# Group norm of the RWKV heads per chunk, the output projection's left column half first, and the decode state update in 36 VectorE steps

**Profiler page.** How to read it: one execution, slowest core, us unless ns; L and a number is a source line. 1 busy time by engine, 2 the same in 40 slices (tenths; PEclk the granted TensorE clock), 3 DMA queues, 4 the chain that set the end, 5 groups by cost and what they waited for, 6 DMA issues and landing times.

```text
span 1222.5 us, 22353 instructions
## 1 busy us (share of the span) xinstructions
PE 1082.8 (89%) x9697; PEld 990.6 (81%) x9697; DVE 579.1 (47%) x960; ACT 383.1 (31%) x683; POOL 195.1 (16%) x263
## 2 busy tenths in 40 slices
PE   5898899685998969899885798999999999999696
PEld 4898798574665558788773797999999999999596
DVE  2748783775567653524427626333333332221542
ACT  3433253445245532111113125222222221111531
POOL 9796602520000010400220000000000000000000
PEclk9898999897678899758797798999999999999899
DMA  7341347520070010000000121233233222233021
GB/s 208 86 104 54 103 124 242 153 60 1 1 224 19 1 51 3 2 2 2 2 24 19 52 85 54 79 94 104 74 99 104 73 92 95 96 95 104 1 70 70
DMA packets 82326, 89.44 MB, mean 73 GB/s; under 512 B 13407, under 2 KB 77093, under 8 KB 80821
## 3 DMA queue, kind: packets, MB, share of 16 engines
q1 hardware_dynamic: 74832, 65.12, 17.8%
q0 software_dynamic: 5616, 16.38, 4.2%
q10 hardware_dynamic: 1780, 6.52, 1.4%
HBM read 78.72 MB, written 11.37 MB: 74 GB/s over the span
## 4 chain that ended last, share of the span: by engine, by line
PE 69%; DVE 15%; POOL 6%; issue 4%; ACT 3%; DMA 2%; POOLq 1%; ACTq 0%; SPq 0%; DVEq 0%
PE psum L810 40%; PE psum L843 3%; PE psum L758 3%; PE psum L1210 2%; PE psum L1256 2%; PE psum L1239 2%; PE psum L1264 2%; PE psum L1086 2%; PE psum L1125 1%; POOL arena L579 1%; DMA ring<-in_w_in 1%; PE psum L1078 1%; PE psum L789 1%; POOL XR L582 1%; PE psum L1304 1%
## 5 line engine op out<-in xcount | busy, mean ns | idle before, releaser
L810 PE MATMUL psum<-x_hi,w_hi 128*128 128x260 f32 x960 | 274.9, 286 | 12.0 <-DVE x_lo L1932 6.2
L810 PE MATMUL psum<-x_lo,w_hi 128*128 128x260 f32 x960 | 274.2, 286 | 0.0
L810 PE MATMUL psum<-x_hi,w_lo 128*128 128x260 f32 x960 | 273.1, 285 | 0.0
L810 PEld LDWEIGHTS psum<-x_hi,w_hi 128*128 128x128 f32 x960 | 182.9, 190 | 13.2 <-DVE x_lo L1932 6.6
L810 PEld LDWEIGHTS psum<-x_lo,w_hi 128*128 128x128 f32 x960 | 183.2, 191 | 0.1
L810 PEld LDWEIGHTS psum<-x_hi,w_lo 128*128 128x128 f32 x960 | 183.2, 191 | 0.0
L1925 DVE TENSOR_TENSOR w_lo<-ring,w_hi 128x2048 fp32r<-128x2048 f32 (+1 forms) x42 | 94.1, 2241 | 186.2 <-ACT w_hi L1451 186.2
L1451 ACT ACTIVATE w_hi<-ring 128x2048 fp32r<-128x2048 f32 (+1 forms) x42 | 78.4, 1868 | 119.4 <-PE psum L810 119.4
L758 PE MATMUL psum<-ident,arena 128*128 128x128 f32 (+3 forms) x368 | 65.3, 320 | 45.6 <-DMA arena<-in_x_sample 9.2
L758 PEld LDWEIGHTS psum<-ident,arena 128*128 128x128 f32 (+3 forms) x368 | 47.4, 162 | 69.1 <-issue 13.2
L810 PE MATMUL psum<-act_hi,w_hi 128*128 128x260 f32 x352 | 99.6, 283 | 0.0
(11 more groups left out here) (403 smaller groups left out, 2045.7 us busy)
## 6 DMA issues: line engine op xcount, KB each, us to landing
ring<-in_w_gate SPq DMA_DIRECT2D x11, 1024.0 KB, 5.4
ring<-in_w_up SPq DMA_DIRECT2D x11, 1024.0 KB, 5.3
ring<-in_w_down SPq DMA_DIRECT2D x8, 1024.0 KB, 5.0
ring<-in_w_in SPq DMA_DIRECT2D x14, 512.0 KB, 5.3
rwkv_factors<-arena ACTq DMA_DIRECT2D x4, 1024.0 KB, 8.8
ring<-in_cmp_w SPq DMA_DIRECT2D x4, 1024.0 KB, 6.6
arena<-rwkv_factors SPq DMA_DIRECT2D x4, 1024.0 KB, 8.0
ring<-in_w_ple_gate SPq DMA_DIRECT2D x4, 1024.0 KB, 4.9
```

Of the source, the lines that this page charges most:

```text
L810: mm(pss[h][:, 0:hi - lo], w[:, k, j * P:(j + 1) * P], x[:, k0 + k, lo:hi], start=(start and k == 0 and i == 0), stop=(stop and last))\
```

**Old kernel.**

- three executions, us: 1222.79, 1237.83, 1237.92 (median 1237.83)
- the profiled execution, us: 1224.42, span 1222.5
- PE busy: 1082.8 us (89% of the span)
- DVE busy: 579.1 us (47%)
- ACT busy: 383.1 us (31%)
- POOL busy: 195.1 us (16%)
- chain that ended last: PE 69%, DVE 15%, POOL 6%, issue 4%, ACT 3%, DMA 2%

**Reference program.**

```python
def step(S, inp):                       # RWKV: prompt over 512 tokens, samples over one
    r_t, w_t, k_t, v_t, a_t, b_t = inp
    sa = jnp.einsum('bhij,bhj->bhi', S, a_t)
    S = S * w_t[:, :, None, :] + sa[..., None] * b_t[:, :, None, :] + v_t[..., None] * k_t[:, :, None, :]
    return S, jnp.einsum('bhij,bhj->bhi', S, r_t)
mu = jnp.mean(y, axis=-1, keepdims=True)                  # per head, 64 values
var = jnp.mean(jnp.square(y - mu), axis=-1, keepdims=True)
y = ((y - mu) * lax.rsqrt(var + GN_EPS)).reshape(B, T, RW) * lp['ln_w'] + lp['ln_b']
y = (y + bonus.reshape(B, T, RW)) * gate
x = x + jnp.concatenate([o_nsa, o_rwkv], axis=-1) @ lp['w_out']
hf = rmsnorm(x, lp['norm_ffn'])
x = x + (jax.nn.silu(hf @ lp['w_gate']) * (hf @ lp['w_up'])) @ lp['w_down']
```

**Change tried.**

- The decode state update leaves GpSimd. VectorE does it in 4 quarters of 9 steps each (7 products or sums and 2 reductions of 128x512), two steps at a time between the levels, from chunk 0 on.
- The group norm is done per chunk of 128 tokens for all four feature tiles at once, and for the 8 decode columns apart, during the levels of the chunk that follows. One product with a centring matrix gives the centred values; ScalarE squares and copies them. Only chunk 3's group norm stands behind the last chunk. The bias `ln_b` is added to the bonus beforehand.
- The output projection sums in two parts, tiles 0 to 3 and tiles 4 to 7. Tiles 0 to 3 of the first column half are issued for its first output rows in and behind chunk 3, then tiles 4 to 7, then the second column half. The splitting of the first two weight chunks and of tiles 0 to 3 into high and low parts moves into the chunks.

```diff
-                Sh = S[:, h * 16:(h + 1) * 16, :]
-                eng.tensor_tensor(S2, Sh, over_rows(1), ALU.mult)\
-                    .then_inc(pl.done, pl.tick(f"sa_in{h}"))
-                eng.wait_ge(*at(f"sa_sum{h}"))
-                eng.tensor_tensor(Sh, Sh, over_rows(0), ALU.mult)\
-                    .then_inc(pl.done, pl.tick())
-                eng.tensor_tensor(S2, rows_of(sa, h), over_rows(2), ALU.mult)\
...
-                eng.tensor_tensor(S2, Sh, over_rows(4), ALU.mult)\
-                    .then_inc(pl.done, pl.tick(f"yd_in{h}"))
-                eng.wait_ge(*at(f"yd_sum{h}"))
-            eng.wait_ge(*pl.latest())
+            eng.wait_ge(*at("dstate_y3"))
...
+            def gn_means(c):
+
+                eng.wait_ge(*at(f"ye{c}"))
+                ps = open_(f"gm{c}")
+                mm(gn_bank(ps, c), centre, gn_y(c), start=True, stop=True)\
+                    .then_inc(pe.done, pe.tick(f"gm{c}"))
+
+            def gn_squares(c):
+
+                eng.wait_ge(*at(f"gsq{c}"))
+                ps = open_(f"gv{c}")
+                mm(gn_bank(ps, c), blk[:, :], gn_sq(c), start=True, stop=True)\
+                    .then_inc(pe.done, pe.tick(f"gv{c}"))
+
+            def gn_gates(c):
+
+                lo, n = GN_COLS[c]
+                ps = open_(f"gg{c}")
+                eng.wait_ge(*at("g2w"))
+                for f in range(4):
+                    mm(ps[:, f * n:(f + 1) * n], g2w[:, f * P:(f + 1) * P], XR[:, 13, 1 + lo:1 + lo + n], start=True, stop=True)\
+                        .then_inc(pe.done, pe.tick(*([f"gg{c}"] if f == 3 else ())))
+
...
+            def wo_first(m):
+
+                if m % 2 == 0:
+                    eng.wait_ge(*at(("lo", ("wo", m // 2))))
+                wo_banks[m] = {0: open_(f"wo{m}h0", 2 + m)}
+                dense(f"wo{m}", ("wo", m // 2), m % 2, o_hi0, x_lo, 4, 0, stop=False, pss=wo_banks[m], wait=None if m else "olo", halves=(0,))
...
+                    if c and n == 2:
+                        gn_means(c - 1)
+                    elif c and n == 8:
+                        gn_squares(c - 1)
+                    elif c and n == 32:
+                        gn_gates(c - 1)
+                    if last and n == 4:
+                        decode_y()
+                    elif last and n == 8:
+                        gn_means(QT)
+                    elif last and n == 16:
+                        gn_squares(QT)
+                    elif last and n == 32:
+                        gn_gates(QT)
...
                 if c + 1 < QT:
                     chunk_l(c + 1)
-                ps = open_(f"sa{c}")
+                else:
+                    wo_first(0)
...
+            for m in range(1, 4):
+                wo_first(m)
+            eng.wait_ge(*at("ye3"))
+            ps = open_("gm3", 1)
+            mm(gn_bank(ps, 3), centre, gn_y(3), start=True, stop=True)\
+                .then_inc(pe.done, pe.tick("gm3"))
             eng.wait_ge(*at("Hend"))
-            ps = open_("wk")
+            ps = open_("wk", 0)
             for f in range(4):
                 turn_(ps[0:HD, f * P:(f + 1) * P], Hs[:, f, :], P)\
+            eng.wait_ge(*at("gsq3"))
+            ps = open_("gv3", 7)
+            mm(gn_bank(ps, 3), blk[:, :], gn_sq(3), start=True, stop=True)\
+                .then_inc(pe.done, pe.tick("gv3"))
+            for m in range(1, 4):
+                dense(f"wo{m}", ("wo", m // 2), m % 2, x_hi, x_lo, 4, 4, start=False, pss=wo_banks[m], halves=(0,), w0=4)
+            ps = open_("gg3", 6)
             for f in range(4):
...
+            for m, b in zip(range(4), (0, 1, 7, 2)):
+                wo_banks[m] = {1: open_(f"wo{m}h1", b)}
+                dense(f"wo{m}", ("wo", m // 2), m % 2, x_hi, x_lo, 4, 0, stop=False, pss=wo_banks[m], wait=None if m else "olo", halves=(1,))
+            for m in range(4):
+                dense(f"wo{m}", ("wo", m // 2), m % 2, x_hi, x_lo, 4, 4, start=False, pss=wo_banks[m], wait=None if m else "olo", used=(m % 2 == 1), halves=(1,), w0=4)
+            banks((6, 3, 4, 5, 0, 1, 7, 2))
...
+                    g = f"wo{2 * c + j}"
+                    pss = {0: open_(f"{g}h0"), 1: open_(f"{g}h1")}
+                    dense(g, ("wo", c), j, o_hi0, x_lo, 4, 0, stop=False, pss=pss, halves=(0,))
+                    dense(g, ("wo", c), j, x_hi, x_lo, 4, 4, start=False, pss=pss, halves=(0,), w0=4)
+                    dense(g, ("wo", c), j, x_hi, x_lo, pss=pss, used=(j == 1), halves=(1,))
...
+            def gn_centre(c):
+
+                eng.wait_ge(*at(f"gm{c}"))
+                eng.activation(gn_sq(c), gn_bank(bank(f"gm{c}"), c), ACT.Square)\
+                    .then_inc(ac.done, ac.tick(f"gsq{c}"))
+                eng.activation(gn_y(c), gn_bank(bank(f"gm{c}"), c), ACT.Copy)\
+                    .then_inc(ac.done, ac.tick(("free", f"gm{c}")))
+
+            def gn_root(c):
+
+                eng.wait_ge(*at(f"gv{c}"))
+                if c >= 2:
+                    eng.wait_ge(*at({2: "gn0", 3: "gn4", 4: "gn1"}[c]))
+                eng.activation(gn_rs(c), gn_bank(bank(f"gv{c}"), c), ACT.Sqrt, scale=1.0 / HD, bias=eps[:, 1:2])\
+                    .then_inc(ac.done, ac.tick(f"grt{c}", ("free", f"gv{c}")))
+
+            def o_hi(k0, h, into=x_hi):
+
+                lo, hi = HALFS[h]
+                eng.activation(into[:, k0:k0 + 4, lo:hi], oT[:, k0:k0 + 4, lo:hi], ACT.Copy)\
+                    .then_inc(ac.done, ac.tick(f"ohi{k0}h{h}"))
...
+                    if c and n == 2:
+                        gn_centre(c - 1)
+                    elif c and n == 8:
+                        gn_root(c - 1)
+                    if c == 1 and n == 16:
+                        o_hi(0, 0, o_hi0)
...
+                        elif n == 16:
+                            gn_root(QT)
+                            eng.wait_ge(*at("y2p"))
+                            hi_of_chunk(("wo", 0))
+                        elif n == 32:
+                            hi_of_chunk(("wo", 1))
                 if c:
...
+            eng.wait_ge(*at("wk"))
+            eng.wait_ge(*at("dstate_y3"))
+            eng.wait_ge(*at("yf2"))
+            o_hi(4, 0)
+            gn_centre(3)
+            o_hi(0, 1)
+            gn_root(3)
+            eng.wait_ge(*at("yf3"))
+            o_hi(4, 1)
...
+            def decode_state(q):
+
+                Sq, S2q = S[:, q * 8:(q + 1) * 8, :], S2[:, q % 2 * 8:q % 2 * 8 + 8, :]
+                eng.wait_ge(*at("dvr"))
+                eng.wait_ge(*at("S"))
+                tt(S2q, Sq, of_keys(1), ALU.mult)\
+                    .then_inc(v_.done, v_.tick(f"dstate_m{q}"))
+                yield
+                eng.wait_ge(*at(f"dstate_m{q}"))
+                eng.tensor_reduce(sa[:, q * 8:(q + 1) * 8], S2q, AX.X, ALU.add)\
+                    .then_inc(v_.done, v_.tick(f"dstate_r{q}"))
+                yield
+                tt(Sq, Sq, of_keys(0), ALU.mult)\
+                    .then_inc(v_.done, v_.tick(f"dstate_d{q}"))
+                yield
...
+            def gn_scale(c, fs):
+
+                rs, y = gn_rs(c), gn_y(c)
+                eng.wait_ge(*at(f"grt{c}"))
+                for f in fs:
+                    eng.reciprocal(rs[:, f, :], rs[:, f, :])\
+                        .then_inc(v_.done, v_.tick())
+                eng.wait_ge(*v_.latest())
+                for f in fs:
+                    stt(out=y[:, f, :], in0=y[:, f, :], scalar=col("ln_w", f), in1=rs[:, f, :], op0=ALU.mult, op1=ALU.mult)\
+                        .then_inc(v_.done, v_.tick(f"gn{c}"))
+
...
+                    if c and n in (16, 32):
+                        gn_scale(c - 1, (0, 1) if n == 16 else (2, 3))
+                    if c or n >= 8:
+                        decode_step()
+                        decode_step()
+                    if c == 1 and n == 32:
+                        o_lo(0, 0, o_hi0)
+                    if c == QT - 1 and n == 32:
+                        gn_scale(QT, range(4))
+                if c == QT - 1:
+                    lo_of_chunk(("wo", 0))
...
                         chunk_products(c + 1, unit)
+                decode_step()
+                decode_step()
+                if c:
+                    gn_gate(c - 1)
+                if c == QT - 1:
+                    gn_gate(QT)
...
+                    decode_step()
+                    decode_step()
+                else:
+                    lo_of_chunk(("wo", 1))
...
-                (kind, into), h = (("sa", sa), ("yd", yd))[c % 2], c // 2
-                eng.wait_ge(*v_.latest())
-                eng.wait_ge(*at(f"{kind}_in{h}"))
-                eng.tensor_reduce(into[:, h * 16:(h + 1) * 16], S2, AX.X, ALU.add)\
-                    .then_inc(v_.done, v_.tick(f"{kind}_sum{h}"))
...
-            lo_of_chunk(("wo", 0))
-            lo_of_input("o", tiles=range(4))
-            centred(1)
-            gated(0)
-            centred(2)
-            gated(1)
-            centred(3)
```

(139 more changed lines are left out.)

79 lines of the change are left out of this document (20 added, 59 removed).

**Estimate beforehand.** The prediction took TensorE to bound nearly the whole program, except a VectorE chain between last chunk and output projection. Its terms, 38 + 5 - 18 = 25 us saved, gave 1209 us, range 1188 to 1230 us.

**Outcome.** Faster: a run takes 4.0% less time than it did.

The changed kernel takes 1182.05 us (median of four executions, 1177.59 to 1185.29). The kernel before took 1230.5 us beside it (four executions, 1222.79 to 1237.92). The ratio is 0.960, 95% interval 0.952 to 0.969: faster by 4%. Two executions of the kernel before lie near 1223 us and two near 1238 us, so its median falls between them: against 1223 us the gain is some 41 us, against the median 48 us.

The account below looks back on a forecast made before the run.

Parts of the forecast that it names:

- The slow start of a chunk, perhaps 5 us: At chunk starts, GpSimd's large operations slow VectorE and TensorE waits; losing this saves perhaps 5 us over three chunks.
- a little more if TensorE keeps its clock: Whole kernel: TensorE, busy without the gap, may keep its clock and gain a little beyond 25 us; no size given.
- The stretch to the projection's end becomes 38 us less: From the last chunk's state to the projection's end: 93 us become about 47 projection, 4 group norm, 4 waits.
- 18 us back inside the chunks: Added work inside the chunks costs 10 us on TensorE, 4 us of exposed VectorE work and 4 us of weight splits.
- the group norm's TensorE products: Inside the chunks: three products for each of three chunks, about 1.1 us each, 10 us on a nearly full TensorE.
- VectorE's waits: Inside the chunks: of VectorE's decode steps (about 25 us) and group norm work, 4 us counted as exposed.
- the weight splits: In chunk 3: splitting weights into high and low parts exposes another 4 us.
- The strongest way to the other side: Every level: VectorE becomes the limit, 25 us of decode steps and 17 us of group norm exposed; about 1247 us.

**Why the prediction was wrong.**

The prediction was 1209 us, between 1188 and 1230; the measured time is 1182 us. The direction was right, the gain was twice what was summed up (25 us forecast by the terms; 48 us measured by the medians, 46.5 us by the profiled spans, some 41 us against the faster two executions of the kernel before).

**The main cause of the measured outcome.** The gain has two parts. In the profiled executions the stretch from the last chunk's state to the end of the projection fell from 93.9 to 53.7 us, and the second of the four chunks (chunk 1) from 61.6 to 48.2 us. Putting the decode state update alone on VectorE already took the kernel from 1226.2 to 1189.2 us; group norm and projection added some 7 us to that. About half of those 37 us, 20 us, lie in chunk 1 and come from one collision: in its first level a VectorE sum of 128x128 took 2.33 us instead of 0.29 us beside a GpSimd product, TensorE stood for 2.35 us, and its granted clock was 0.50 from 502 to 556 us. Starting GpSimd's products of chunks 1 and 3 a few microseconds later, with nothing else changed, took chunk 1 from 61.6 to 41.6 us and the kernel from 1223.7 to 1206.0 us, although chunk 0 ended 9 us later there, about half of it at half clock that the edit does not explain.

**"The slow start of a chunk, perhaps 5 us" over three chunks: the step that failed.** The prediction saw that GpSimd's products slow VectorE at a chunk's start, and priced it by TensorE's stops alone. The half clock behind the first stop was the larger part: without the collision chunk 1 took 20 us less, of which the stop itself is 2.35 us. Over chunks 1 to 3 the state update alone on VectorE gained 24.2 us (141.2 to 117.0 us) where the sum had 5. That the clock belongs to the stop was shown the other way round too: a stop of 2.22 us put into the changed kernel, with GpSimd idle, brought 54 us at half clock back and cost 14 us. The prediction had "a little more if TensorE keeps its clock", and gave it no term (its 1209 us leaves about 4 us for it), though the profile's row of granted clock stood at 7 and 5 tenths in the two slices from 489 to 550 us.

**"The stretch to the projection's end becomes 38 us less": right,** 40.2 us. But it has three parts. 9.4 us went with the state update alone, because the decode output no longer goes through DRAM behind the last chunk. The prediction read the 46 us ahead of the projection as a VectorE chain; the first 8.8 us of them, from 637.61 to 646.41 us, were the decode output's last sum, its two transfers and its transpose. The group norm per chunk, together with the earlier splits of weights and attention tiles, gave 18.7 us (84.5 to 65.8 us, with the projection held back), the overlap 12.1 us.

**"18 us back inside the chunks": near in size.** Chunks 1 to 3 took 41.6, 41.3 and 34.1 us with the state update alone and 48.2, 46.8 and 39.0 us with group norm and projection too: 17 us. That base already has the 36 steps in it, and the 17 us have 2.82 us of projection in them, so the parts agree less well than the sum; against GpSimd only started later (41.6, 39.4 and 32.7 us), which has no steps on VectorE, it is 20.3 us. Against the kernel before, only chunks 2 and 3 show a rise, of 6.2 us, since the collision's gain lies over it. Of the expected causes the group norm's TensorE products are borne out, three of 1.06 to 1.16 us in a chunk where 1.1 us each was counted; how the rest divides between VectorE's waits and the weight splits was not measured. Without the 36 steps chunks 1 to 3 were 7.8 us shorter and the kernel 4.6 us, which its spread covers: the steps are cheap, but no run fixes their price.

**The sum.** The parts do not add: the state update alone won 37 us, everything but the state update 29 us, both together 48 us. The second kernel also lacked the long half clock in chunk 1 (47.9 us), so both count that gain. The forecast also began from 1237.8 us, the upper of the values that this kernel takes; later series had medians of 1230.5, 1226.2 and 1223.7 us. From the last, the same terms give about 1199 us.

**The strongest way to the other side,** VectorE as the limit of every level with 1247 us, did not come: TensorE was busy for 57.56 of 60 us from 466 to 526 us, where VectorE did the steps of chunks 0 and 1.

**What stays open.** With everything but the state update changed, the same collision stopped TensorE for 2.34 us in chunks 1 and 2, and the clock was back at 1.00 within 7 us; so it was in chunk 2 of the kernel before. The waits were alike there: in the 6 us around the stop TensorE was busy for 3.66 us in chunk 1 of that kernel and for 3.62 us in chunk 1 of the kernel before. Where it came back, the clock had been at half until a few microseconds ahead of the stop; in the two kernels with 54 us at half clock it had been full for 30 us and more. The kernel with GpSimd's products started later had half clock from 490 to 501 us too, so it is the state update alone on VectorE (full clock from 466 to 520 us, no stop) and the stop put in by hand that tie the long half clock to the stop. That is all the runs show of the difference, so when a stop costs 20 us and when next to nothing is not known. Nor was it found why some kernels had the half clock at the end of chunk 0 (4 to 7 us) and others not; comparisons of kernels here are no better than that.

**What to carry to other kernels.**

Price a stop of TensorE by the granted clock behind it, not by its length: read the clock in narrow windows around each stop, and take a slow stretch that begins there as part of what the stop costs. Whether one will follow could not be told here beforehand: four stops of the same length had none of that size. Where GpSimd's large operations meet short VectorE ones with all operands in SBUF on TensorE's path, try moving them by a few microseconds before moving work between engines: here one wait alone took the kernel from 1223.7 to 1206.0 us. And a serial stage in front of a dense product can be cut by doing it per chunk: of the 40 us that the tail lost, about half went that way and under a third by overlap, at a price of 17 us inside the chunks.

**What the runs showed of the hardware.**

- Two stops of 2.35 and 2.22 us, after more than 30 us at full clock, were each followed by half clock from 502 to 556 us, while TensorE was busy for 53.26 and 52.59 of those 54 us. The clock stayed low although the engine was at work.
- The clock also fell with no stop ahead of it. With the projection's overlap or not, with GpSimd or not, it was 0.50 for 11 to 17 us near the end of most chunks. With everything but the state update changed, TensorE was busy for 17.58 of the 18 us before such a fall, and 17.00 of the 17 us at half clock. The Trainium skill, "TensorE: Matmul & The Clock Gate", section "What's actually happening", says that activity releases the throttle; these rows show a low clock while the profile has the engine busy throughout, and the measurement decides.
- GpSimd's product of 128x1024 stretched a VectorE sum of two SBUF operands from 0.29 to 2.33 us, while VectorE's product with one operand in PSUM took 0.28 us beside the next such product, at 500.56 us. The Trainium skill, "SBUF — State Buffer", section "Who interferes with whom", says that a VectorE instruction with two SBUF inputs contends with a GpSimd instruction that reads SBUF and one with at most one SBUF input, outside the 2-port modes, does not; by these rows the trace agrees.
